# Probability transposes behind the second group of projection products in an attention step

**Profile.** How to read it: one execution, slowest core, us unless ns; L and a number is a source line. 1 busy time by engine, 2 the same in 40 slices (tenths; PEclk the granted TensorE clock), 3 DMA queues, 4 the chain that set the end, 5 groups by cost and what they waited for, 6 DMA issues and landing times.

```text
span 1886.1 us, 25022 instructions
## 1 busy us (share of the span) xinstructions
PE 1868.8 (99%) x9150; PEld 1574.6 (83%) x9150; DVE 1395.9 (74%) x2034; ACT 744.9 (39%) x1123; POOL 222.2 (12%) x246
## 2 busy tenths in 40 slices
PE   9999999999999999999999999999999999999998
PEld 8888888889888888888888888888888888888886
DVE  7787777952676877777897777777536688777777
ACT  5333333435555333333344242424455543424243
POOL 2000000153323000000100000003343220000001
PEclk9999999999999999999999999999999999999999
DMA  5222223235742322222413232233557322222231
GB/s 205 89 111 89 111 89 134 108 120 173 209 107 90 112 89 111 89 111 89 148 58 130 89 111 89 111 111 110 157 153 211 93 106 89 111 89 111 89 112 45
DMA packets 43603, 214.89 MB, mean 114 GB/s; under 512 B 8612, under 2 KB 11108, under 8 KB 20120
## 3 DMA queue, kind: packets, MB, share of 16 engines
q1 hardware_dynamic: 40664, 198.25, 29.5%
q0 software_dynamic: 2880, 15.90, 3.6%
HBM read 196.18 MB, written 17.93 MB: 114 GB/s over the span
## 4 chain that ended last, share of the span: by engine, by line
PE 93%; DVE 3%; issue 1%; DMA 1%; SPq 1%; ACT 0%; POOL 0%; ACTq 0%; DVEq 0%
PE psum L1061 83%; PE psum L1283 5%; PE psum L1380 1%; PE psum L1101 1%; PE psum L1370 1%; PE psum L1358 1%; SPq L485 1%; DVE wloB L1540 1%; DVE st L1639 1%; DMA rawA<-in_a_w 1%; PE psum L1480 0%; PE psum L1309 0%; DVE negm L1986 0%; DVE res L1615 0%; PE psum L1495 0%
## 5 line engine op out<-in xcount | busy, mean ns | idle before, releaser
L1061 PE MATMUL psum<-xhi,whiA 128*128 128x512 f32 (+1 forms) x768 | 286.6, 373 | 3.1 <-DVE wloA L1550 2.3
L1061 PE MATMUL psum<-xlo,whiA 128*128 128x512 f32 (+1 forms) x768 | 285.1, 371 | 0.0
L1061 PE MATMUL psum<-xhi,wloA 128*128 128x512 f32 (+1 forms) x768 | 285.1, 371 | 0.0
L1061 PE MATMUL psum<-xlo,whiB 128*128 128x512 f32 x704 | 273.9, 389 | 0.0
L1061 PE MATMUL psum<-xhi,whiB 128*128 128x512 f32 x704 | 273.9, 389 | 0.0
L1061 PE MATMUL psum<-xhi,wloB 128*128 128x512 f32 x704 | 273.9, 389 | 0.0
L1061 PE MATMUL psum<-whiD,hl 128*128 128x512 f32 x768 | 265.2, 390 | 3.3 <-DVE res L1615 3.3
L849 ACT ACTIVATE s<-psum 128x512 f32<-128x512 f32 x40 | 23.9, 598 | 542.4 <-PE psum L1061 542.4
L1738 DVE SCALAR_TENSOR_TENSOR res<-psum,res 128x1024 f32<-128x1024 f32 x120 | 146.6, 1221 | 80.7 <-PE psum L1061 80.7
L1738 DVE SCALAR_TENSOR_TENSOR nat<-psum,nat 128x1024 f32<-128x1024 f32 x144 | 175.7, 1220 | 26.5 <-PE psum L1061 26.5
L1061 PEld LDWEIGHTS psum<-whiD,hl 128*128 128x128 f32 x768 | 144.2, 188 | 35.3 <-DVE res L1615 4.6
(11 more groups left out here) (234 smaller groups left out, 3518.7 us busy)
## 6 DMA issues: line engine op xcount, KB each, us to landing
rawA<-in_a_w SPq DMA_DIRECT2D x62, 1024.0 KB, 6.3
rawB<-in_b_w SPq DMA_DIRECT2D x54, 1024.0 KB, 4.7
rawD<-in_d_w SPq DMA_DIRECT2D x46, 1024.0 KB, 4.7
stacks<-hl SPq DMA_DIRECT2D x192, 64.0 KB, 1.7
whiD<-stacks POOLq DMA_DIRECT2D x10, 768.0 KB, 5.9
wloD<-stacks POOLq DMA_DIRECT2D x10, 768.0 KB, 5.8
gbr<-in_gb_row SPq DMA_DIRECT2D x5, 1024.0 KB, 8.3
stacks<-wloD SPq DMA_DIRECT2D x48, 64.0 KB, 1.7
```

What stands on the lines that cost most here:

```text
L1061: ins = t_.matmul(out_, a_, b_, start=(start and k == 1), stop=(stop and k == n), skip_group_check=check)
```

**Timings so far.**

| | us |
|---|---|
| median of 3 runs | 1888.66 |
| lowest and highest | 1885.68, 1889.04 |
| the profiled execution's own time | 1887.82 |
| its span | 1886.1 |
| PE (matmul) busy | 1868.8 (99%) |
| PEld (weight load) busy | 1574.6 (83%) |
| DVE (VectorE) busy | 1395.9 (74%) |
| ACT (ScalarE) busy | 744.9 (39%) |

**Task.**

```python
# forgetting attention: 6 heads of 64, one softmax map each
s = einsum(q, k) * scale + c_q - c_k          # c: cumulative log forget gate
p = softmax(where(causal, s, -1e30))
y = einsum(p, v)
# differential attention: 4 heads, two maps of 32 each, ALiBi
s = einsum(q, k) * scale - slopes * dist
p = softmax(where(causal, s, -1e30))
y = einsum(p[:, :, 0] - lam * p[:, :, 1], v)  # then an RMS norm
...
m = concatenate([y_fox, y_diff, y_sgu]) @ w_out
```

**Modification.** In a step, the transposes of the probabilities of step G-1 are issued after the second group of `between`, not ahead of it. The value products of G-2 then stand directly ahead of the second group, and the transposes directly ahead of the next step's scores, or of `turn_y` in the steps that have one.

```diff
                     next(between, None)
                     if G >= 2:
                         values(G - 2)
+                    next(between, None)
                     if G >= 1:
                         turn_p(G - 1)
-                    next(between, None)
                     if (b, k) in TURNS:
                         turn_y(l, TURN_AT.index((b, k)))
```

**After the run.** About level: a run takes 0.39% more time than it did.

The changed kernel takes 1894.65 us (median of 5 runs, 1892.04 to 1896.42); the kernel before, timed beside it, 1886.63 us. The ratio is 1.0039 with an interval of 1.0027 to 1.0052, or 5.1 to 9.8 us: slower, by some 0.4%. The profiled execution took 1892.04 us, the fastest of the five.

A forecast was written before the change was run, and what follows sets the result against it. TensorE was taken to bound the kernel where the change acts; 1 to 2 us gained from waits against 1 to 2 us for extra format changes summed to about zero, so 1888.3 us, range 1885.0 to 1892.5.

The forecast's parts named there:

- the waits ahead of the transposes: TensorE weight loads waiting for mixed probabilities, 2.6 us in ten places; three projection products moved ahead should make them vanish.
- some of it returns behind the differential heads: There VectorE and ScalarE run their own chain, so much of the removed wait returns at the next value products.
- the gain: Shorter TensorE weight-load waits at transposes and value products: 1 to 2 us counted, under a ceiling of 5.7 us.
- the price of the further blocks: One more four-byte-to-projection format change on TensorE in about 62 of 80 steps: 0.02 to 0.03 us each, 1 to 2 us.
- the strongest way to be wrong: Score matmuls behind transposes expose a hidden 0.08 us weight load in 62 steps: 1893.5 us; slower overall had chance 0.18.
- the room of the copy: ScalarE's copy needs 0.63 plus 0.60 us; transposes (0.42), three products (0.7) and next scores between just cover 1.23.
- The sum: Gain of 1 to 2 us against 1 to 2 us for format changes: about zero, 0.68 chance within 0.2%.

**Why the prediction was wrong.**

The prediction was about no change, 1888.3 us within 1885.0 to 1892.5, from a kernel before that three runs had put at 1888.66 us; the kernel took 1894.65 us beside 1886.63 for the kernel before (five runs), a ratio of 1.0039 (1.0027 to 1.0052).

**Main cause.** ScalarE takes its instructions in order, and its copy of the turned probabilities stands ahead of other work: the eviction of the next query or key, and of the transposed attention output (`turn_y`). With the transposes behind the second group, that copy waits, and the other work with it. VectorE's next row maximum stands behind the low part of what ScalarE evicts, so the exponentials and the next copy are late, and the value products wait for that copy: 9.8 us of weight-load waits instead of 3.1, and 3.8 us of TensorE idle instead of 0.3. With that work put ahead of the copy on ScalarE, and TensorE's order left as changed, the kernel took 1886.76 us (0.9999 of the kernel before). With the transposes late in all but the 13 steps a layer (of 39) that have such work or open a half body, it took 1886.64 us; late in these 13 alone, 1893.54 us (in its traced execution 3.7 us have another cause, told in the last section). In the traces the two attention loops are 5.5 us longer, and 3.3 of them are this queue: the reordering on ScalarE takes 4.7 us from them in the changed kernel and 1.4 in the kernel before.

**Right: the waits ahead of the transposes vanish.** 2.6 us of weight-load waits became 0.2, and the second body's seventh step fell from 3.32 to 2.71 us in the first layer. Right also that some of it returns behind the differential heads: the third body's first step rose from 3.54 to 3.74 us in the first layer, and stays at 3.74 with ScalarE reordered.

**Not borne out: the gain.** The prediction counted 1 to 2 us of gain from those waits. With ScalarE reordered in both kernels, so that the queue is out of the way, the weight-load waits ahead of transposes and value products are 3.7 us with the early order (1.7 and 2.0) and 4.8 with the late one (0.2 and 4.6): the wait moved and did not shrink.

**Right in size: the price of the further blocks.** The prediction had put 0.02 to 0.03 us on each, 1 to 2 us in all, and named a larger price (0.08 us, 1893.5 us in all) as the strongest way to be wrong. In the 20 steps a layer with one block more and no wait the mean was 0.026 us; over all 27 steps without a wait it was 0.036, 1.0 us a layer. With both kernels' ScalarE reordered, the late order cost 1.85 us, waits included. The time named for that way came near the measured one, but by another cause, which is luck: with 18 of the 31 extra blocks a layer kept, the kernel did not get slower at all.

**Wrong: the room of the copy.** The prediction compared the time from the transposes to the value products with the copy's own 0.63 us of latency and 0.60 us of work, found that it "just" fits, and stopped there. What it left out is the queue behind the copy. In one passage that the traces let one follow (third body, seventh step, first layer), a delay of 0.92 us at one copy (0.20 of it because the whole step began later) went through ScalarE's eviction, VectorE's subtraction and row maximum and the exponential, and came out at the next copy as 0.93 us (522.66 to 523.59), where the value products had 0.14 us of slack. The sum had no term for this; it is the step that failed. It is worth 3.3 us in the traces.

**ScalarE's idle time was no reserve.** ScalarE is busy for 39% of the span, but what it has is a queue. The Trainium skill says in "PSUM — Partial Sum Buffer", section "Engine vs sequencer instructions", that the queues of ScalarE, VectorE and GpSimd are strictly first in, first out. The traces agree: in the changed kernel TensorE had ended `turn_y` at 517.55 us (516.95 and 0.60), but its eviction started at 520.16, behind a copy that had waited 0.62 us; with the order turned round it ran at 517.86 us, ahead of the transposes that the copy waits for (518.16 us).

**What stays open.** The two traces show 5.5 us in the loops; the runs differ by 7.4 (0.0039 of 1886.63), with an interval of 5.1 to 9.8, and the profiled execution of the changed kernel was its fastest. So 2.6 us of the median (1894.65 - 1892.04) may have a cause that this trace does not show. A candidate that no run tested is the clash of VectorE and GpSimd in the last section. If it is at work, some of what the two kernels of 1886.64 and 1886.76 us win back is not the queue, for in their traces the two instructions stand well apart. The 5.5 us do not hang on it: no trace but that of the kernel with the transposes late only in 13 steps has the long hold.

**To carry to other kernels.**

Before an instruction is made later, read what stands behind its consumer in that engine's queue, and follow those to the engine that sets the end; a low busy share does not make the queue free. The kernel whose copies wait 31 us in all took 1886.76 us, and the one whose copies wait 35 us took 1894.65: what was queued behind the copy differed. Where a consumer must become later, put independent work of the same engine ahead of it.

**What the runs showed of the hardware.**

A change between a float32 and an fp32r block cost TensorE little: the 20 steps a layer with one block more and no wait were 0.026 us longer on average.

In the run with the transposes late only in 13 steps, one VectorE multiply of two SBUF operands took 2474 ns instead of its median 282 ns, while GpSimd began a 2.40 us subtraction. VectorE's multiply (L1976 there, L1973 in the kernel before) in that run, then the engines at that place, TensorE's wait behind it, and the row of a stretch: its bounds and length, busy us of PE, PEld, DVE, ACT and POOL, granted clock, DMA share, GB/s:

```profile
L1976 DVE TENSOR_TENSOR nat<-nat,drs x16: 278/282/2474, 515.9 to 1499.4; 128x128 f32<-128x128 f32 x16
```

```profile
1450.93 3.08 DVE L1976 TENSOR_TENSOR nat<-nat,drs 128x128 f32<-128x128 f32 x4
...
1451.25 2.40 POOL L654 TENSOR_TENSOR wloA<-rawA,whiA 128x1024 fp32r<-128x1024 f32 x1 [1.62 <-ACT whiA L734]
...
1455.15 0.43 PE L1380 MATMUL psum<-vals,s 128*128 128x64 f32 x2 [1.84 <-ACT s L976]
```

```profile
1456.00:1459.40 3.40, 3.40 (x12) 2.72 (x11) 1.50 (x6) 0.87 (x2) 0.93 (x2) 0.50 0.37 96
```

Four multiplies took 3.08 us there and 0.89 us at the same place in the other profiled kernels, and that passage of two steps (third body, steps 7 and 8 of the second layer) took 8.76 instead of 5.04 us. The row maximum behind the multiplies was late, and TensorE stood idle for 1.84 us ahead of the value products. After that idle time the granted clock was 0.50 from 1456.0 to 1459.4 us, the lower of the two levels (1.2 GHz), and full again behind it; in no other trace did it fall within the attention loops. The 3.7 us are thus idle time and half clock together.

The Trainium skill says in "SBUF — State Buffer", section "SBUF: two separate sides", that a VectorE instruction with two SBUF inputs and a GpSimd one that reads SBUF contend for a shared pair of ports: the one that starts first holds it for its whole length, and the other waits. The length of the hold agrees with it in this one case. The late transposes bring the two closer. From the end of VectorE's four multiplies to the start of GpSimd's subtraction it was 0.69 us in the first layer before (516.28 to 516.97) and 0.06 after (517.16 to 517.22). In the second layer the two overlapped by 0.05 us already before, and by 0.31 after:

```profile
1451.76 0.89 DVE L1973 TENSOR_TENSOR nat<-nat,drs 128x128 f32<-128x128 f32 x4
...
1452.33 2.56 POOL L654 TENSOR_TENSOR wloA<-rawA,whiA 128x1024 fp32r<-128x1024 f32 x1 [1.87 <-ACT whiA L734]
```

There the multiplies kept their time, and the subtraction took 2.56 us instead of 2.38. In the kernel with the transposes late in all but those 13 steps, and in both kernels with ScalarE reordered, the distance was at least 0.74 us in both layers, and their times spread over 1.4 to 2.2 us (11 runs each); the times of the kernel before (28 runs), of the changed one (5) and of the one with the 13 steps (6) spread over 4.4 to 5.1. That fits a hold in some executions of the latter three. It is not shown: one trace has the hold, and no run moved GpSimd's subtraction.
